# Scores of two query blocks in one step, and two fp32 weight units fewer, in a two-block transformer kernel

## The diff under test

Four edits. The first four units of `w_in`, all fp32 before, become two fp32 and two split ones. The scores of the two query blocks of a head (first attention) or head pair (second) are computed in one step, both blocks side by side in two banks, which are held until the second block's softmax has read them. The values of the second attention are computed in one step for both query blocks, the two halves of the array's columns in alternation. `ORDER1` and `ORDER2` are new strings.

```diff
-ORDER1 = "0100021001202011211000202200211201021220120011121202001212001001200012010210102222..."
-ORDER2 = "4134310441444103400402332342013240142414411001421111004204400122142230132404014304..."
+ORDER1 = "0010202002012100112102211001000102120210021102122210210121002012000200101210201221..."
+ORDER2 = "3443224021244224134220130111200313213034104001204211140132004004022112201430003014..."
...
-    units += [("n", "w_in", f) for f in range(4)] + [("s", "w_in", f) for f in range(4, 8)]
+    units += [("n", "w_in", f) for f in range(2)] + [("s", "w_in", f) for f in range(2, 8)]
...
-    halves(0, ("cv0", "cv2"), "w_in", (0, 1, 2, 3), lambda: None)
+    halves(0, ("cv0",), "w_in", (0, 1), lambda: None)
     P.step("split_ba")
     P.step("conv", 0)
-    P.step("conv", 2)
-    for f in (4, 6):
+    for f in (2, 4, 6):
         finish(pair(f"cv{f}", "w_in", (f, f + 1), ("h", 0)))
...
         def scores(n):
-            for m in range(2):
-                P.fill(f"s1{n}{m}")
+            if n % 2 == 0:
+                for m in range(2):
+                    kept.append(P.take(hold=True))
+                    P.fill(f"s1{n // 2}{m}", kept[-1], frees=2)
+                P.step("products1", n // 2)
             P.step("scores1", n)
+            if n % 2:
+                P.held.difference_update(kept)
+                kept.clear()
...
             if n:
-                hp = (n - 1) // 2
-                if n % 2:
-                    ko = P.take(hold=True)
-                    P.fill(f"pv2{hp}0", ko, frees=0)
-                else:
-                    P.fill(f"pv2{hp}1", ko)
-                P.step("values2", n - 1)
                 if n % 2 == 0:
-                    P.held.discard(ko)
+                    P.fill(f"pv2{n // 2 - 1}")
+                    P.step("values2", n // 2 - 1)
                 yield
...
-            def scores(tag, q, k, n):
-                h, qb = n // 2, n % 2
-                nk = 128 * (qb + 1)
+            def scores(tag, q, k, h):
...
-                for m in range(2):
-                    p = open_bank(f"s{tag}{n}{m}")
-                    filled(e.matmul(p[:, 0:nk], q[64 * m:64 * m + 64, h, tok(qb)], k[64 * m:64 * m + 64, h, 0:nk],
-                                    start=True, stop=True), f"s{tag}{n}{m}")
+                both = [open_bank(f"s{tag}{h}{m}") for m in range(2)]
+                for qb in range(2):
+                    nk = 128 * (qb + 1)
+                    for m in range(2):
+                        ins = e.matmul(both[m][:, 128 * qb:128 * qb + nk], q[64 * m:64 * m + 64, h, tok(qb)],
+                                       k[64 * m:64 * m + 64, h, 0:nk], start=True, stop=True)
+                        if qb:
+                            filled(ins, f"s{tag}{h}{m}")
...
-            def values2(n):
-                hp, qb = n // 2, n % 2
-                p = open_bank(f"pv2{hp}{qb}")
-                wait_after(f"pt2{n}")
+            def values2(hp):
+                p = open_bank(f"pv2{hp}")
                 wait_after("v20")
                 wait_after("v21")
-                for m in range(2):
+                for qb in range(2):
+                    wait_after(f"pt2{2 * hp + qb}")
                     for kb in range(qb + 1):
-                        c = (m * (qb + 1) + kb) * 128
-                        h = 2 * hp + m
-                        ins = e.matmul(p[64 * m:64 * m + 64, qb * 128:qb * 128 + 128], vv2[:, kb, h * 64:h * 64 + 64],
-                                       PT2[:, n % 2, c:c + 128], start=(kb == 0), stop=(kb == qb))
-                filled(ins, f"pv2{hp}{qb}")
+                        for m in range(2):
+                            c = (m * (qb + 1) + kb) * 128
+                            h = 2 * hp + m
+                            ins = e.matmul(p[64 * m:64 * m + 64, qb * 128:qb * 128 + 128], vv2[:, kb, h * 64:h * 64 + 64],
+                                           PT2[:, qb, c:c + 128], start=(kb == 0), stop=(kb == qb))
+                filled(ins, f"pv2{hp}")
```

More of the change, by code:

```diff
@@ L26 @@
 PAIR_END = {1: "GpLLUaLHbcq", 2: "aLGpLbcUxLHdyLq"}
-ORDER1 = "01000210012020112110002022002112010212201200111212020012120010012000120102101022221212200212210120201012120210200200"
-ORDER2 = "41343104414441034004023323420132401424144110014211110042044001221422301324040143040002143414044142430001031441441104020200032404401232430213212030012402441442400302234410233234323004020032322303023402444243332303440022032000233424030402024002044"
+ORDER1 = "00102020020121001121022110010001021202100211021222102101210020120002001012102012221212020112200212012201212001200200"
+ORDER2 = "34432240212442241342201301112003132130341040012042111401320040040221122014300030140411204404133020111140224130420021140032121020302022300411232434030032203420304344302244044243203333340442400232233204400232030030230443432004020242400420"
 SPLIT_GATES = (0, 1, 2, 3, 4, 5, 6, 7)
@@ L329, in halves @@
                 P.main += 1
-            i = P.unit("n", name, f, lead=3 - n)
+            i = P.unit("n", name, f, lead=len(fs) - 1 - n)
             P.of[i] = (tags[n // 2], n % 2, ("h", norm))
             ids.append(i)
-        for n in range(4):
+        for n in range(len(fs)):
             P.step("half", ids[n], 0, norm)
@@ L342, in halves @@
                 P.uses(ids[n])
-        P.need(ids[3], lead=2)
+        P.need(ids[-1], lead=2)
     def last_four(norm, tag, name, ks, src, block):
@@ L561, in values @@
                 P.held.discard(held.pop())
-        held = []
+        held, kept = [], []
         for n in range(5):
@@ L781, in attention2 @@
     def attention2():
+        kept = []
         for n in range(9):
@@ L785, in attention2 @@
                     yield
-                for m in range(2):
-                    P.fill(f"s2{n}{m}")
+                if n % 2 == 0:
+                    for m in range(2):
+                        kept.append(P.take(hold=True))
+                        P.fill(f"s2{n // 2}{m}", kept[-1], frees=2)
+                    P.step("products2", n // 2)
                 P.step("scores2", n)
+                if n % 2:
+                    P.held.difference_update(kept)
+                    kept.clear()
                 yield
@@ L1543, in _ @@
                 "values2": values2, "keep": keep, "mod": mod, "gate_rows": gate_rows, "mean": mean, "variance": variance,
-                "scores1": lambda n: scores("1", qd, kd, n), "scores2": lambda n: scores("2", q2, k2, n),
+                "products1": lambda h: scores("1", qd, kd, h), "products2": lambda h: scores("2", q2, k2, h),
             }
@@ L1931, in softmax @@
                 mx = smx[:, 4 * z:4 * z + 2]
+                at = 128 * (n % 2)
                 for m in range(2):
[L1933 to L1938, removed]
+                    name = f"s{tag}{n // 2}{m}"
+                    p = wait_full(name)
+                    freed(e.tensor_tensor_reduce(out=S2[:, m, 0:nk], in0=p[:, at:at + nk], in1=bias[m], scale=1.0,
+                                                 scalar=-3e38, op0=ALU.add, op1=ALU.max, accum_out=mx[:, m:m + 1]), name)
+                for m in range(2):
+                    f = F[f"s{tag}{n // 2}{m}"]
+                    w.wait_ge(f.e, f.after - 1 + n % 2)
                 ts(mx, mx, -1.0, ALU.mult).then_inc(sems["mxn"], 1)
@@ L1983, in soft2, with values2 @@
                 inverse(sm, at)
[L1985 to L1989, removed]
+            def values2(hp):
+                w.wait_ge("o2h", hp + 1)
+                tt(fl[:, hp, :], o2[hp], fh[:, hp, :].bitcast(F32), ALU.subtract).then_inc(sems["o2l"], 1)
             def mod_sum(n):
@@ L2419, in turn2, with values2 @@
                 if n >= 2:
-                    wait_full(f"pv2{(n - 2) // 2}{n % 2}")
+                    wait_full(f"pv2{(n - 2) // 2}")
                 freed(af(PT2[:, n % 2, 0:256 * nb], p[:, 0:256 * nb], ACT.Copy), f"pt2{n}")
[L2423 to L2431, removed]
+            def values2(hp):
+                name = f"pv2{hp}"
+                p = wait_full(name)
+                wait_full("gt3")
+                freed(af(o2[hp], p[:, 0:256], ACT.Identity, bias=col("b_in", 8 + hp)), name)
+                wait_after(name)
+                af(fh[:, hp, :], o2[hp], ACT.Copy).then_inc(sems["o2h"], 1)
             def tables(n):
```

## The program it belongs to

```python
# first block, attention: q, k (B,T,4,2,64), one block of 128 queries
s = einsum('bqhmd,bkhmd->bhmqk', q_blk, k) + bias       # causal mask
p = softmax(s)
p = p[:, :, 0] - lam * p[:, :, 1]
o = einsum('bhqk,bkhe->bqhe', p, v)
# first block, projections
h = rmsnorm(x, attn_norm_w)
proj = h @ w_in                                          # 1024 x 3080
# second block, attention: 8 heads of 64
scores = einsum('bcqhd,bckhd->bhcqk', qc, kb) * 64 ** -0.5 + bias
out = einsum('bhcqk,bckhd->bcqhd', softmax(scores), vb)
```

## Baseline

| what | before |
| --- | --- |
| time, median of 3 runs (range) | 744.35 us (743.52 to 744.8) |
| time of the profiled execution | 743.32 us |
| span of the profiled execution | 741.4 us |
| TensorE (PE) busy | 727.0 us, 98% |
| VectorE (DVE) busy | 606.3 us, 82% |
| ScalarE (ACT) busy | 442.2 us, 60% |
| share of PE in the chain that ended last | 88% |
| granted TensorE clock, mean | 0.998 |

### Profiler output for the unedited kernel

The page is one execution under the profiler, slowest core; times in us unless marked ns, Lnnn a source line. Parts: engine busy times, 40 slices in busy tenths (PEclk is TensorE's granted clock), DMA queues, the critical chain, the costliest instruction groups (busy, mean ns, idle before and its releaser), DMA issues.

```text
span 741.4 us, 12430 instructions
## 1 busy us (share of the span) xinstructions
PE 727.0 (98%) x4680; PEld 649.4 (88%) x4680; DVE 606.3 (82%) x1038; ACT 442.2 (60%) x777; POOL 24.5 (3%) x32
## 2 busy tenths in 40 slices
PE   7999999999999999999999999999999999999996
PEld 7988999978988888888879899999888888888884
DVE  5768879866788788888888998878867888888787
ACT  5474355664755555545575466776467576666655
POOL 0021000000100000000000000000010200000000
PEclk9999999999999999999999999999999999999999
DMA  8863626552688898999525554345427556656631
GB/s 299 279 212 117 198 90 198 171 158 97 206 312 288 293 346 298 344 304 354 180 77 180 183 172 158 114 143 199 144 86 236 188 175 200 204 191 198 195 118 57
DMA packets 40382, 147.57 MB, mean 199 GB/s; under 512 B 4482, under 2 KB 4610, under 8 KB 40068
## 3 DMA queue, kind: packets, MB, share of 16 engines
q1 hardware_dynamic: 39600, 142.91, 58.2%
q10 hardware_dynamic: 724, 3.88, 1.4%
HBM read 145.72 MB, written 1.05 MB: 198 GB/s over the span
## 4 chain that ended last, share of the span: by engine, by line
PE 88%; DVE 7%; ACT 2%; issue 1%; DMA 1%; POOL 1%; DVEq 0%; SPq 0%; ACTq 0%
PE bank L1132 18%; PE bank L1137 10%; PE bank L1190 7%; PE bank L1191 7%; PE bank L1195 7%; PE bank L1117 7%; PE bank L1120 7%; PE bank L1118 7%; PE bank L1327 4%; PE bank L1181 3%; DVE arena L1571 2%; DVE wlo L1565 1%; PE bank L1454 1%; PE bank L1267 1%; PE bank L1265 1%; PE bank L1264 1%
## 5 line engine op out<-in xcount | busy, mean ns | idle before, releaser
L1565 DVE TENSOR_TENSOR wlo<-raw,whi 128x1024 fp32r<-128x1024 f32 x212 | 258.8, 1236 | 12.6 <-ACT whi L2168 11.7
L2168 ACT ACTIVATE whi<-raw 128x1024 fp32r<-128x1024 f32 x212 | 218.5, 1050 | 14.9 <-DMA raw<-w_dram 12.3
L1132 PE MATMUL bank<-hhl,whi 128*128 128x512 f32 x640 | 159.4, 391 | 0.0
L1132 PEld LDWEIGHTS bank<-hhl,whi 128*128 128x128 f32 x640 | 117.3, 188 | 22.5
L1117 PE MATMUL bank<-hhl,whi 128*128 128x256 f32 x440 | 127.7, 290 | 0.2
L1120 PE MATMUL bank<-hhl,wlo 128*128 128x256 f32 x440 | 124.7, 283 | 0.7 <-DVE wlo L1565 0.7
L1118 PE MATMUL bank<-hhl,whi 128*128 128x256 f32 x440 | 124.4, 283 | 0.0
L2168 ACT ACTIVATE arena<-bank 128x256 f32<-128x256 f32 (+2 forms) x135 | 54.6, 419 | 77.8 <-PE bank L1137 48.8
L1137 PEld LDWEIGHTS bank<-hhl,wlo 128*128 128x128 f32 x640 | 87.3, 190 | 6.2
L1137 PE MATMUL bank<-hhl,wlo 128*128 128x256 f32 x640 | 89.2, 282 | 0.0
L1117 PEld LDWEIGHTS bank<-hhl,whi 128*128 128x128 f32 x440 | 84.2, 191 | 2.5 <-issue 1.7
(11 more groups left out here) (190 smaller groups left out, 1008.6 us busy)
## 6 DMA issues: line engine op xcount, KB each, us to landing
raw<-w_dram SPq DMA_DIRECT2D x268, 512.0 KB, 4.6
arena<-rows_dram ACTq DMA_DIRECT2D x1, 1536.0 KB, 9.3
X<-x_dram SPq DMA_DIRECT2D x2, 512.0 KB, 4.4
arena<-bias_dram ACTq DMA_DIRECT2D x1, 1024.0 KB, 8.2
out_dram<-X SPq DMA_DIRECT2D x4, 256.0 KB, 2.0
const<-const_dram ACTq DMA_DIRECT2D x1, 640.0 KB, 5.3
arena<-bias_dram ACTq DMA_DIRECT2D x1, 512.0 KB, 6.2
cols<-cols_dram SPq DMA_DIRECT2D x1, 281.0 KB, 5.1
```

Source lines behind the costliest of these rows:

```text
L1132: e.matmul(p[:, :], whi[:, s, c], hhl[:, k, :, :], start=(k == 0), stop=False)
L1565: return e.tensor_tensor(out, a, b, op)
L2168: return e.activation(out, a, func, scale=scale, **kw)
```

## Measured

The edit saved 0.88% of the run time.

The changed kernel took 737.12 us (median of 5 runs, 736.89 to 738.2) where the kernel before took 744.35 us. The ratio is 0.9912, with a 95% interval of 0.9898 to 0.9925: 5.6 to 7.6 us less. The forecast was 741.2 us, and its range began at 739.0. The profiled execution took 737.01 us with a span of 735.2 us, 6.2 us under the span before.

What follows compares the result with a forecast made beforehand. TensorE was taken to bound the kernel, busy for 727.0 of 741.4 us. The terms summed as 744.35 - 1.4 (start) - 2.3 (attentions) + 0.6 (waits and shared visits), about 741.2 us, range 739.0 to 744.3.

Steps and rivals of the forecast that it cites:

- The start: First weight units of w_in: two fp32 units becoming split units save 2 x 0.69 = 1.4 us, all reaching the end.
- The price of a visit: Both attentions on TensorE: 0.19 us per visit beyond unchanged matmuls; 12 fewer score and second-value visits save 2.3 us.
- The deduction for held banks, new orders and visits that already stood together: Attention steps on TensorE: half a microsecond to one taken off for bank waits and already shared visits, 0.6 us in the sum.
- The way to the other side: Delta rule's and attention's fills wait for VectorE behind two held banks: 8 head steps, some 0.7 us each, 746.3 us; slower 0.12.

## Looking back

### Why the prediction was too small

The main cause of the gain is that a head's two score steps became one step of TensorE within an order of work that suits it. With each head's scores split into two visits of TensorE again and everything else of the change kept, the kernel took 743.17 us beside 743.78 us before, 0.14 per cent less by the ratio of the runs, where the whole change takes 737.12 us and 0.88 per cent less. With the old orders put back instead, the joined scores and held banks of the change took 752.48 us beside 743.69 us. The start alone gave 0.31 per cent, so the held banks, the new orders and the joined values cost more than they gained without the joined scores. In the two mixing stages the joined scores are worth 5.4 us (118.85 + 120.36 against 115.02 + 118.81): 3.4 us less in which TensorE is busy and 2.0 us less in which it stands idle.

Between the two profiles the span fell by 6.2 us where the forecast had 3.1 us. Three terms make up the difference. The start gave 1.8 us instead of 1.4 us. TensorE's busy time in the mixing stages fell by 3.65 us instead of 2.3 us. Its idle time there fell by 0.9 us where the forecast took off 0.6 us.

**The start (forecast: 1.4 us less, all of it reaching the end) was right, and a little small.** Two fp32 weight units became split units. Alone this made the kernel 0.31% faster, and in the whole change the stretch from the first weight matmul to the gates' matmul fell from 26.21 to 24.43 us, 1.78 us. The part that was missed is mostly a gap of some 0.3 us between the fp32 and the split units, which is not there after.

**The price of a visit (forecast: 0.19 us for each time TensorE goes into the half-array form and out of it, with the matmuls themselves unchanged) was mis-sized.** 0.19 us around a step was right; that the matmuls stay as long as they were was not. A head's two steps took 0.42 and 0.63 us, the joined one takes 0.86 us: 0.19 us less inside, too. So a head gives 0.38 us and not 0.19 us, and undoing the joining alone made the second mixing stage 120.36 - 118.81 = 1.55 us longer, four times that. In the second values a third term was left out: with the halves of the columns in alternation a joined step took 0.81 us, without alternation 1.07 us. By these terms TensorE's own saving in the attentions is 8 x 0.38 = 3.0 us for the scores and, as an estimate from the 3.65 us of busy time, under a microsecond for the values, instead of 2.3 us for both.

The Trainium skill, "TensorEngine Tiling (Array Packing)", section "Key Properties", says that a change of the tiling mode drains TensorE. The traces fit that on the way in: the projection matmuls start 0.12 us apart, a full-array fp32 matmul follows a projection after 0.12 us too (138.30 to 138.42 us in the kernel after), and a scores step after 0.21 us. The gap behind a step, 0.22 us, does not show it, because behind full-array fp32 matmuls it is 0.20 us (140.12 to 140.32 us).

**The deduction for held banks, new orders and visits that already stood together (forecast: 0.6 us lost) had the wrong sign, and is the step that failed, beside the mis-sized visit.** In the kernel before, TensorE waited 1.0 us ahead of the transposes of the delta rule's output, and its list of waits had a row for it; the forecast did not ask what the change would do to it. It vanished. The joining of the scores is what keeps it away under the new orders: with two visits put back it was 1.4 us. In that kernel VectorE stood idle for 2.34 us until TensorE came to the last block's scores, and the delta rule's last scaling queued up behind; with both blocks' scores made in one step, at 131.13 us, VectorE did its part at 138.75 us without waiting. In the kernel before, the last thing that VectorE waited for ahead of this scaling was another one, GpSimd (0.97 us, to 149.56 us). Two more waits of 0.4 us, which come with the two visits, are not there with the joined scores either; together with the longer steps they make 118.85 us of the stage where the change has 115.02 us. The forecast also counted four side banks; by the plan there are six through most of the first mixing stage, of which four can be held.

**The way to the other side (forecast: fills wait for VectorE behind held banks, some 0.7 us a head, 746.3 us in all) was a real mechanism, under-priced, and the new orders disarm it.** The table has the length of the first mixing stage in six kernels. Some of them have the new start as well, which alone moved this stage by 0.23 us.

| first mixing stage, us | two visits, banks free | two visits, banks held | one visit, banks held |
| --- | --- | --- | --- |
| old orders | 117.46 | 128.76 | 129.59 |
| new orders | 118.09 | 118.85 | 115.02 |

Holding two banks costs 11.3 us under the old orders and 0.8 us under the new ones. In the one wait that was followed, of 3.0 us, TensorE waited for a bank that VectorE had not yet emptied. Joining the scores saves 3.8 us under the new orders. What it does under the old ones stays open: in the two kernels with 128.76 and 129.59 us TensorE's granted clock fell to 0.50 (1.2 GHz) during such a wait, which cost it an estimated 1.7 and 3 us, more than the 0.8 us between them. The new orders by themselves cost 0.6 us here and 1.85 us in the second mixing stage (745.91 us beside 743.69 us for the whole kernel). So no sum over single edits gives the result, and the forecast was such a sum. In the second mixing stage held banks alone cost nothing (120.87 us against 120.88 us, old orders); no delta rule asks for banks there.

What stays open: which places of the two order strings matter was not tried. The values' own share was not measured by itself; with two visits for the scores the second mixing stage was 120.88 - 120.36 = 0.52 us under the kernel before, which is the joined values, the held banks and the new order together.

### What to carry to other kernels

Price a merged TensorE step inside as well as around: merging two half-array steps saved as much between its own matmuls as at its two ends. Before subtracting something for possible waits, list the waits that the kernel already has and ask of each whether the change moves its releaser earlier. Where buffers are held longer, the order of steps and the holding are one change: measured apart, each of them made this kernel slower, and it took both of them and the joined steps to make the mixing stages shorter.

### What was not expected of the hardware

The order of the matmuls within a scores step made no difference when they lie on the two halves of the array's rows (0.86 to 0.87 us in both orders), but when they write the two halves of its columns, alternating them took 0.81 us for twelve and grouping them 1.07 us. The start of the first weight matmul varied by 1.56 us over the eight profiles, and by 1.30 us (9.67 to 10.97 us) among the three kernels whose start is the same as before, a fifth of the gain under study. So spans of single profiles should not be compared without it. A wait of 3 us could cost more than itself where the granted clock fell to 0.50 in it: the joined scores under the old orders took 750.6 and 751.0 us in runs with a mean clock of 0.998, and 754.0 us in runs with 0.994.

After the change the chain that ended last goes through VectorE for 16% of the span, 7% before, and in the second mixing stage VectorE is busy for 108.34 of 118.81 us: so, as an argument that no run here tests, VectorE may set the pace there after a few more savings on TensorE.
